# The first panels and x of a hybrid decoder layer: twelve transfers by part, or seven by row block

**Profile.** How to read it: one execution, slowest core, us unless ns; L and a number is a source line. 1 busy time by engine, 2 the same in 40 slices (tenths; PEclk the granted TensorE clock), 3 DMA queues, 4 the chain that set the end, 5 groups by cost and what they waited for, 6 DMA issues and landing times.

```text
span 221.1 us, 3944 instructions; the slowest of 8 cores (220.2 to 221.1 us)
## 1 busy us (share of the span) xinstructions
PE 211.8 (96%) x1593; PEld 203.8 (92%) x1593; DVE 169.9 (77%) x326; ACT 113.2 (51%) x145; POOL 142.5 (64%) x79
## 2 busy tenths in 40 slices
PE   7799999999999999999999999999999999999980
PEld 7699999999999999999999999999999888888870
DVE  2475459999999996898999999974972695405675
ACT  5464587433645729968455286355453367331010
POOL 2457579998819899189775149999788906280121
PEclk9999999999999999999999999999999999999995
DMA  6899995998555669885599460656755566510022
GB/s 141 268 303 261 385 329 179 259 341 304 206 190 193 194 197 239 255 261 163 160 271 292 166 188 4 202 178 193 230 154 190 190 187 196 141 49 0 0 95 95
DMA packets 7921, 43.37 MB, mean 196 GB/s; under 512 B 864, under 2 KB 992, under 8 KB 3680
## 3 DMA queue, kind: packets, MB, share of 16 engines
q1 hardware_dynamic: 7904, 43.13, 63.5%
HBM read 42.08 MB, written 1.05 MB: 195 GB/s over the span
## 4 chain that ended last, share of the span: by engine, by line
PE 92%; DMA 3%; DVE 1%; SPq 1%; issue 0%; POOL 0%; DVEq 0%; ACT 0%
PE banks L422 60%; PE banks L445 7%; PE banks L572 7%; PE banks L571 7%; PE banks L573 7%; DMA start_stage<-in_start 3%; PE banks L465 3%; PE banks L529 1%; PE banks L553 1%; SPq L370 1%; POOL w_split L784 0%; DVE residual L1144 0%; DVE residual L1137 0%; DVEq L149 0%; ACT w_split L677 0%
## 5 line engine op out<-in xcount | busy, mean ns | idle before, releaser
L788 POOL TENSOR_TENSOR w_split<-w_stage,w_split 128x1024 fp32r<-128x1024 f32 (+1 forms) x46 | 110.5, 2424 | 31.8 <-ACT w_split L628 31.8
L422 PE MATMUL banks<-x_hi,w_split 128*128 128x256 f32 (+1 forms) x480 | 87.1, 281 | 0.0
L422 PEld LDWEIGHTS banks<-x_hi,w_split 128*128 128x128 f32 x480 | 74.4, 188 | 0.0
L628 ACT CAST w_split<-w_stage 128x2048 fp32r<-128x2048 f32 (+1 forms) x32 | 59.4, 1857 | 28.2 <-PE banks L573 11.8
L939 DVE SCALAR_TENSOR_TENSOR banks<-conv_in,columns,banks 128x256 f32<-128x256 f32 x174 | 70.5, 477 | 0.0
L422 PE MATMUL banks<-x_lo,w_split 128*128 128x256 f32 (+1 forms) x240 | 67.6, 282 | 0.0
L422 PEld LDWEIGHTS banks<-x_lo,w_split 128*128 128x128 f32 x240 | 45.1, 188 | 0.0
L883 DVE TENSOR_TENSOR w_split<-w_stage,w_split 128x2048 fp32r<-128x2048 f32 x8 | 20.8, 2597 | 16.0 <-ACT w_split L628 16.0
L571 PE MATMUL banks<-w_split,y_split 128*128 128x512 f32 (+1 forms) x70 | 26.2, 375 | 0.0
L572 PE MATMUL banks<-w_split,y_split 128*128 128x512 f32 (+1 forms) x70 | 26.2, 374 | 0.0
L573 PE MATMUL banks<-w_split,y_split 128*128 128x512 f32 (+1 forms) x70 | 25.9, 370 | 0.0
(11 more groups left out here) (116 smaller groups left out, 300.2 us busy)
## 6 DMA issues: line engine op xcount, KB each, us to landing
w_stage<-in_weights SPq DMA_DIRECT2D x30, 1024.0 KB, 6.7
out_rows<-in_out_rows SPq DMA_DIRECT2D x1, 1536.0 KB, 12.3
start_stage<-in_start SPq DMA_DIRECT2D x4, 272.0 KB, 6.4
start_stage<-in_start SPq DMA_DIRECT2D x2, 544.0 KB, 10.2
start_stage<-in_start SPq DMA_DIRECT2D x4, 256.0 KB, 7.4
start_stage<-in_start SPq DMA_DIRECT2D x2, 512.0 KB, 11.1
w_stage<-in_weights SPq DMA_DIRECT2D x2, 512.0 KB, 15.6
mem_stage<-in_mem SPq DMA_DIRECT2D x1, 1024.0 KB, 22.7
```

What stands on the lines that cost most here:

```text
L422: m = pe.matmul(dst, w, v, start=(n == 0), stop=(n == len(terms) - 1))
L628: act.copy(whl[:, j % WR, 0, e], wstage[:, j % WR, e]).then_inc(w_hi, 1)
L788: pool.tensor_tensor(whl[:, j % WR, 1, e], wstage[:, j % WR, e], whl[:, j % WR, 0, e].bitcast(F32), ALU.subtract).then_inc(w_lo_pool, 1)
```

**Timings so far.**

| what | before |
| --- | --- |
| kernel, median of 3 runs | 223.35 us |
| the profiled execution, its own time | 223.07 us |
| its span in the trace (slowest core; all cores 220.2 to 221.1) | 221.1 us |
| TensorE matmuls busy | 211.8 us (96%) |
| VectorE, GpSimd, ScalarE busy | 169.9, 142.5, 113.2 us |
| mean rate of the transfers, 0 to 36 us | 271 GB/s |
| rate of the transfers from 4, 5 and 6 us on, for 1 us each | 220, 26, 228 GB/s |
| ScalarE's casts of a one-block piece: x, panel 0, panels 1 and 2 (median) | 0.434, 0.404, 0.622 us |
| the same of a two-block piece (longest) | 0.674, 0.615, 1.049 us |
| issue of the twelve start transfers, first and last | 0.8 and 7.2 us |
| issue of the memory, and time to its landing | 11.10 us, 22.7 us |

**Computes.**

```python
h = x @ w_in + b_in
c_a, c_glu, c_gate, g_u, g_v, g_gate, xq, x_gate = split(h)
y_conv = silu(layernorm(depthwise_causal_conv(c_a * sigmoid(c_glu), width 31)))
y_gmlp = gelu(g_u) * (causal 128x128 mixing of layernorm(gelu(g_v)))
y_xatt = 4-head attention of xq over mem @ w_kv + b_kv      # 256 memory tokens
y = concat(y_conv * silu(c_gate), y_gmlp * silu(g_gate), y_xatt * silu(x_gate))
out = layernorm(2 ** 0.25 * x + y @ w_out + b_out)
```

**Modification.** Row block 0 still comes in two transfers. Every other piece comes in one, x with panels 0, 1 and 2 side by side: three of one row block and two of two. The odd pieces wait on the semaphore of the even one before them. The two stage buffers become one, which now lies over the memory's stage as well, so the memory's transfer waits until all the pieces are split. The host packs the input in the new order. The split, the products and their order are as they were.

```diff
-        early = ExitStack()
-        start_stage = sb("start_stage", [P, KD, XW + PC], F32, early)
-        early.close()
...
         early = ExitStack()
-        start_stage_2 = sb("start_stage_2", [P, KD, 2 * PC], F32, early)
+        start_stage = sb("start_stage", [P, KD, XW + 3 * PC], F32, early)
         early.close()
...
             if n % 2 == 0:
                 return start_stage[:, k, XW:XW + PC][:, :, cut]
-            return start_stage_2[:, k, :].rearrange("p k (j e) -> p j k e", j=2)[:, :, :, cut]
+            return start_stage[:, k, XW + PC:].rearrange("p k (j e) -> p j k e", j=2)[:, :, :, cut]
...
             if j in PIECES:
-                return piece_landed[j, n], 16
+                return piece_landed[j, n - n % 2 if j == 0 and n > 2 else n], 16
...
             def load_start(n):
                 k = k_piece(0, n)
-                stage, at = (start_stage, 0) if n % 2 == 0 else (start_stage_2, (k.stop - k.start) * P * (XW + PC))
-                at, width = at + k.start * P * (XW + 3 * PC), (k.stop - k.start) * stage.shape[2]
+                if n == 0:
+                    stage, at = start_stage[:, 0, 0:XW + PC], 0
+                elif n == 1:
+                    stage, at = start_stage[:, 0, XW + PC:], P * (XW + PC)
+                else:
+                    stage, at = start_stage[:, k, :].rearrange("p k e -> p (k e)"), k.start * P * (XW + 3 * PC)
+                width = stage.shape[1]
                 block = start[at:at + P * width].rearrange("(p e) -> p e", e=width)
-                sp.dma_start(stage[:, k, :].rearrange("p k e -> p (k e)"), block).then_inc(landed(0, n)[0], 16)
+                sp.dma_start(stage, block).then_inc(landed(0, n)[0], 16)
...
-            for n in range(XQ):
+            for n in (0, 1, *range(2, XQ, 2)):
                 load_start(n)
             sp.dma_start(cols[:], columns).then_inc(cols_landed, 16)
             for j in range(TOGETHER, 6):
                 load_w(j)
+
+            sp.wait_ge(x_split, len(START_PIECES))
+            sp.wait_ge(w_lo_pool, XQ)
+            sp.wait_ge(w_lo_dve, XQ)
             sp.dma_start(mem_stage[:], mem).then_inc(mem_landed, 16)
```

More of the change, by code:

```diff
@@ L1193 @@
         arrays.append({
-            "in_start": np.concatenate([v[:, end - n:end].reshape(-1) for n, end in zip(START_PIECES, ends) for v in sides]),
+            "in_start": np.concatenate([v[:, 0:1].reshape(-1) for v in sides] +
+                                       [np.concatenate(sides, axis=2)[:, end - n:end].reshape(-1)
+                                        for n, end in zip(START_PIECES[1:], ends[1:])]),
             "in_x_rows": np.ascontiguousarray(x[core * own:(core + 1) * own]),
```

**Outcome.** New time over old: 1.0048, so close to no change.

| | before | after |
| --- | --- | --- |
| kernel, median of 20 executions each | 223.33 us | 224.2 us |
| median without the three disturbed executions on either side | 223.32 us | 224.04 us |
| ratio after / before, 95% interval | | 1.0048, 1.0031 to 1.0065 |
| the profiled execution, its own time | 223.07 us | 225.21 us |
| its span, slowest core (all cores) | 221.1 us (220.2 to 221.1) | 223.3 us (220.9 to 223.3) |

The account below looks back on a forecast made before the run. TensorE was taken to bound the kernel. Row block 1's later start, +0.7 us, less 0.4 for landing sooner, gave +0.3 us, hence 223.6 us, range 222.6 to 224.2; the last blocks' +0.4 was not added.

Parts of the forecast that it names:

- The bottleneck: TensorE bounds the kernel: its own work from 13.24 us on, earlier stalls carried to the end one for one.
- the bound of the last blocks: Panels 1 and 2 of row blocks 4 and 5 ready at about 19.7 us, against 19.30: +0.4 us, not added.
- the credit of 0.4 us for landing sooner: Joint row block 1 lands about 0.4 us sooner through larger rows and five fewer issues; an estimate.
- The later start of block 1: Row block 1's casts queue after one landing; TensorE starts panels 1 and 2 at about 11.8, not 11.07: +0.7 us.
- the memory would cost nothing: The memory's transfer, held back to about 21 us, costs no time, since three panels are queued ahead of it.
- The strongest way to the other side: Joint transfer avoids the 5 to 6 us lull, block 1 lands near 7.5 us: about 222.3 us; chance of faster 0.27.

**Why the prediction was right in direction and wrong in size and place.**

Main cause: in one transfer, row blocks 4 and 5 give TensorE nothing before all of them is there, at 15.75 us in the mean and 16.7 on the latest core, where x and panel 0 used to be there at 13.86; TensorE then waited 0.4 to 1.3 us for their panel 0 on four of the eight cores, and 0.2 to 0.4 us on five in a second profile of the same kernel. With row block 1 put back into two transfers and the last blocks left joint the mean span of a core was still 0.72 us over before; with the last four blocks put back and block 1 left joint it was 0.34; with both put back 0.09 (ratio of the times 1.0006, 0.9978 to 1.0033); with neither, the change itself, 0.83. What a joint block 1 adds once the last blocks are joint, 0.11 us, is hardly more than the noise of such a mean (0.02 to 0.06 us on either side). The two do not add, because a TensorE that is late from block 1 waits less for blocks 4 and 5: that wait was 0.58 us in the mean of the cores with block 1 in two transfers, 0.43 and 0.17 in the two profiles of the change. Row blocks 4 and 5 and row blocks 6 and 7 were only put back together; that it is blocks 4 and 5 is read from the traces, in which no core waited for blocks 6 and 7.

The prediction said +0.3 us: +0.7 for the later start of row block 1's panels 1 and 2, less 0.4 for an earlier landing, with the last blocks as a second bound of +0.4 not added. Measured: a ratio of 1.0048 (1.0031 to 1.0065), about +1.1 us, and 0.89 us by the medians when the same kernel was run again (1.0026, 1.0004 to 1.0048).

- **The bottleneck was right.** TensorE's own work follows from panel 3 on: it takes 6.35 us for panel 3 in every profile, and what it lost before stayed lost. That it follows from 13.24 us on, as was said, held for the kernel before and not for the changed one: the waits for blocks 4 and 5 lie at 17 to 19 us.
- **The step that failed first was the bound of the last blocks,** put at +0.4 us and below block 1's. It looked at their panels 1 and 2, which TensorE reached at 19.30 us before the change, and overlooked their panel 0, which it reached at 17.71. Panel 0 is started on 2.42 us after the landing, so a joint landing at 15.7 gives 18.1, and one at 16.7 gives 19.15. It was also read on one core: the latest of eight sets the time, and the landing of this piece ranged from 15.1 to 16.7 us. Joint last blocks alone cost 0.72 us, a joint block 1 alone 0.34: the weights were the other way round.
- **The second step that failed was the credit of 0.4 us for landing sooner.** It was taken from the larger rows and from how late one second half had landed on one core. The joint block 1 landed at 8.58 us against 8.72 for its second half before, the joint blocks 4 and 5 at 15.75 against 15.70. 720 fewer packets moved the bytes no faster. The rows of the two-block pieces were about 4 KB long before, and not 2 KB as the prediction has it. The Trainium skill (SBUF — State Buffer, "The DMA setup-cost knee") tells one to coalesce DMA-bound transfers into the largest single transfer one can, for the fixed cost of each. Here the transfers stand back to back in one queue, whose DMA engines were busy 0.87 or more of each microsecond from 7 to 16 us, and the trace does not show that gain; what it shows is the price, that the first half is only seen with the second.
- **The later start of block 1 was right in size on the slowest core, and half right in mechanism:** panels 1 and 2 started at 11.90 us against 11.07, +0.83, with the three casts one behind another as reckoned. But TensorE waited for panel 0 of the block, 1.97 us until 10.98, a wait that the reckoning did not have; the same panel was overlooked as at blocks 4 and 5.
- **That +0.7 less 0.4 gives +0.3, about what a joint block 1 cost alone (0.34), is luck:** the credit was not there, and the 0.7 holds for the slowest core of one profile.
- **The granted clock was not in the prediction.** In 6 of the 17 undisturbed executions of the first measurement a core had a mean clock of 0.984 to 0.986; these took 224.94 us in the median, the other 11 took 223.85, against 223.32 for the undisturbed executions of the kernel before. That is what lifts the ratio to 1.0048. In the profiled execution it is even the larger part of the slowest core's delay: 18 products took 4.04 us in place of 2.63, 1.4 of the 2.3 us by which panel 3 began later than on the slowest core before. For the kernel it is an addition and not the cause: in the repeat 0 of 12 had it and the loss was there.
- **That the memory would cost nothing was right:** its cast starts at 33.17 us in the mean of the cores against 33.48 before, though it was issued at 22.4 to 24.3 us (about 21 was said), and on the slowest core before at 11.1. With its wait kept, and row block 1 and the last four blocks put back into two transfers, there was no loss that can be told.
- **The strongest way to the other side did not come:** the transfers moved 97 GB/s between 5 and 6 us on the slowest core where 26 had been, and block 1 still landed at 9.43; even on the earliest core ScalarE began on it only at 7.97.

What stays open is whether the change makes a fallen clock more likely. Counted over all undisturbed executions with clocks on record it is 6 of 29 for the change and 6 of 56 for the kernel before, too near to tell; it is 2 of 12 with only the last four blocks in two transfers, 1 of 12 with only block 1 in two, and 1 of 12 with both.

**What to carry to other kernels.**

When transfers stand back to back in a busy queue, joining two of them does not bring the second forward; it holds the first back until the second is there, here by 1.4 to 1.9 us. Before joining, look at the consumer of each first half, and at the slack it has in every piece, not only in the one that waits now: panel 0 of blocks 4 and 5 was ready 1.6 us before TensorE came to it, lost 1.9, and cost most after. Take the landing from the latest core, not from one.

**What the runs showed of the hardware.**

- A TensorE that worked at 2.4 GHz fell to 1.2 GHz 0.8 us after it had resumed from an idle of 1.97 us (core 1) and 1.4 us after it had resumed from one of 1.98 us (core 5), and stayed there for about 3.4 us; on core 1, 18 products took 4.04 us in place of 2.63. After 1.65 us of idle in another run, and after 1.00 us before the change, it did not fall. The Trainium skill (TensorE: Matmul & The Clock Gate, "What's actually happening") has two clocks only, 1.2 and 2.4 GHz; the trace agrees, with a granted clock of 0.50 or 1.00 and other values only around the microseconds of a change.
- The fall is a matter of the single execution: the changed kernel had it in 6 of 17 executions of one measurement and in 0 of 12 of another, at 1.1 us each in the time of the kernel, and the kernel before had it in 6 of 56.
- Twelve transfers of 256 to 544 KB and seven of up to 1056 KB ended at the same time, 19.2 us in the mean of the cores, with rows of 2 and 4 KB in the one and, but for row block 0, of 4 and 8 KB in the other.
